# A decoder layer with expert retrieval: shares of the output product at the end of the front, ten ring slots early, attention one head per group

### What is the reference?

```python
def peer(xn, wq, subkeys, u, v):
    ...
    q = (xt @ wq).reshape(t, PEER_HEADS, 2, PEER_DKEY // 2)
    sc = jnp.einsum('thcd,hcnd->thcn', q, subkeys).astype(jnp.float32)
    sv, si = lax.top_k(sc, PEER_TOPK)
    cand = (sv[:, :, 0, :, None] + sv[:, :, 1, None, :]).reshape(t, PEER_HEADS, PEER_TOPK * PEER_TOPK)
    best, bi = lax.top_k(cand, PEER_TOPK)
    ...
    def chunk(args):
        xc, ec, gc = args
        h = jnp.einsum('td,tkd->tk', xc, u[ec])
        a = gc * jax.nn.gelu(h)
        return jnp.einsum('tk,tkd->td', a, v[ec])
...
    mix = jnp.concatenate([rms_norm(conv_out, gn_conv[l]), rms_norm(attn_out, gn_attn[l])], axis=-1)
    h = h + mix @ w_out[l]
    h = h + peer(rms_norm(h, ln2[l]), peer_wq[l], peer_subkeys[l], peer_u[l], peer_v[l])
return rms_norm(h, ln_f)
```

### Which lines change?

- The six `yc` shares of tiles 1 to 3, which lay in groups 1 to 5 of tile 0 (gathers 4 to 23) with their additions, are put into the front: three behind the projections of head 2, three behind the transpose of the first indices.
- Gathers use ring slots 8 and 9 from gather 8 on instead of gather 32 (`GROWN`).
- The front projects three heads for the expert keys instead of five (`FIRST_PS`); the other five come in groups 0, 2, 6, 10 and 14 of tile 0, and the top-k steps of tile 0's heads 3 to 7 come one group later.
- `x2_lo`, the low part of the expert input for `xcat`, comes behind the output of the first indices.
- Tile 1's attention starts in group 0 instead of 6 and takes one head in a group instead of two; its tail, its projections and its first indices come one group later. It uses the plan that tiles 2 and 3 have, which are unchanged.

```diff
-GROWN = 32
+GROWN = 8
...
@@ first_plan
     put(20, "act", "x2_hi")
-    put(START, "dve", "x2_lo")
     for h in range(FIRST_PS):
...
     for n, gap in enumerate((19, 19, 20, 20, 20, 21)):
         put_topk(put, n, gap)
+    put(START, "dve", "x2_lo")
     for n in range(6, 9):
         put_topk(put, n, START)
...
-FIRST_PS = 5
-SHADOW = 6
+FIRST_PS = 3
 AHEAD_GAPS = 8
...
-def second_plan():
...
-    at = SHADOW
...
-    pairs = NBH // 2
-    for k in range(pairs):
-        two = (2 * k, 2 * k + 1)
-        for n in two:
-            dve(at + k, "max", n)
-            act(at + k, 3, "exp", n)
-            pe(at + k + 1, 0, "turn", n)
-            act(at + k + 1, 0, "turned", n)
...
-def later_plan():
+def later_plan(cmp, head):
...
-    pe(-2, 2, "cmp_scores")
-    dve(-2, "cmp_shift")
...
+    pe(cmp, 2, "cmp_scores")
+    dve(cmp, "cmp_shift")
...
     for n in range(NBH):
-        dve(n, "max", n)
-        act(n, 3, "exp", n)
-        pe(n + 1, 0, "turn", n)
-        act(n + 1, 0, "turned", n)
-        pe(n + 1, 1, "values", n)
-        act(n + 1, 1, "value_out", n)
+        dve(head + n, "max", n)
+        act(head + n, 3, "exp", n)
+        pe(head + n + 1, 0, "turn", n)
+        act(head + n + 1, 0, "turned", n)
+        pe(head + n + 1, 1, "values", n)
+        act(head + n + 1, 1, "value_out", n)
...
-    at = NBH
+    at = head + NBH
...
@@ def schedule():
-    first, second, later = first_plan(), second_plan(), later_plan()
+    first, second, later = first_plan(), later_plan(0, 1), later_plan(-2, 0)
...
+    shares = [(t, half) for t in range(1, TILES) for half in range(2)]
+    for k, (t, half) in enumerate(shares):
+        gap = ahead[18 if k < 3 else START]
+        gap["pe"].append((t, ("yc", half)))
+        gap = ahead[(19, 19, 20)[k] if k < 3 else START]
+        names = [s for _, s in gap["dve"]]
+        gap["dve"].insert(names.index((("keys", 0), ("cand", 0), ("place", 0), ("x2_lo",), ("keys", 2), ("cand", 2))[k]) + 1,
+                          (t, ("add_yc", half)))
...
-    for h, group in zip(range(FIRST_PS, PH), (5, 9, 13)):
+    for h, group in zip(range(FIRST_PS, PH), (0, 2, 6, 10, 14)):
         at = GRP * group
...
-        put_topk(put, n, GRP * (4 * (n // 3 - 3) + n % 3) + GRP - 1, GRP, GRP + 1)
+        put_topk(put, n, GRP * (4 * (n // 3 - 3) + 1 + n % 3) + GRP - 1, GRP, GRP + 1)
...
-    for k in range(2, 2 * TILES):
-        at = GRP * (k - 1)
-        inside[0][at + 2]["pe"].append((k // 2, ("yc", k % 2)))
-        inside[0][at + 3]["dve"].append((k // 2, ("add_yc", k % 2)))
```

More of the change, by code:

```diff
@@ L249, in first_plan @@
     return plan
-FIRST_PS = 5
-SHADOW = 6
+FIRST_PS = 3
 AHEAD_GAPS = 8
-def second_plan():
-    plan, put = plan_of(2 * NQ)
-    put(NQ - 2, "act", "x2_place", 0)
-    put(NQ - 1, "act", "x2_place", 1)
-    at = SHADOW
[L267 to L284, removed]
-    pairs = NBH // 2
-    for k in range(pairs):
-        two = (2 * k, 2 * k + 1)
-        for n in two:
-            dve(at + k, "max", n)
-            act(at + k, 3, "exp", n)
-            pe(at + k + 1, 0, "turn", n)
-            act(at + k + 1, 0, "turned", n)
[L293 to L324, removed]
-def later_plan():
+def later_plan(cmp, head):
     plan, put = plan_of(2 * NQ + AHEAD_GAPS)
@@ L343, in dve @@
         put(AHEAD_GAPS + GRP * group + GRP - 1, "dve", *step)
-    pe(-2, 2, "cmp_scores")
-    dve(-2, "cmp_shift")
[L347 to L352, removed]
-    for n in range(NBH):
-        dve(n, "max", n)
-        act(n, 3, "exp", n)
-        pe(n + 1, 0, "turn", n)
-        act(n + 1, 0, "turned", n)
-        pe(n + 1, 1, "values", n)
-        act(n + 1, 1, "value_out", n)
+    pe(cmp, 2, "cmp_scores")
+    dve(cmp, "cmp_shift")
+    act(cmp, 3, "cmp_exp")
+    pe(cmp + 1, 0, "cmp_turn")
+    act(cmp + 1, 0, "cmp_turned")
+    dve(cmp, "cmp_coef")
+    pe(cmp + 1, 1, "cmp_values")
+    dve(cmp + 1, "cmp_out")
+    for n in range(NBH):
+        dve(head + n, "max", n)
[4 more added lines that the diff above has]
+        act(head + n + 1, 1, "value_out", n)
         if n % HEADS == HEADS - 1:
-            dve(n + 1, "branch", n // HEADS)
+            dve(head + n + 1, "branch", n // HEADS)
     for n in range(NBH):
-        pe(n, 2, "scores", n)
-    at = NBH
+        pe(head + n, 2, "scores", n)
+    at = head + NBH
     dve(at + 1, "att_norm")
@@ L414, in schedule @@
     ahead = [{e: [(0, s) for s in gap[e]] for e in engines} for gap in first]
+    shares = [(t, half) for t in range(1, TILES) for half in range(2)]
[6 more added lines that the diff above has]
+                          (t, ("add_yc", half)))
     inside = [[{e: [] for e in engines} for _ in range(NQ)] for _ in range(TILES)]
     rest, put = plan_of(NQ)
-    for h, group in zip(range(FIRST_PS, PH), (5, 9, 13)):
+    for h, group in zip(range(FIRST_PS, PH), (0, 2, 6, 10, 14)):
         at = GRP * group
[L419 to L423, removed]
+        put(at, "pe", "pq", h, 0)
+        put(at + 1, "pe", "pq", h, 1)
+        put(at + 1, "act", "pq_out", h)
         put(at + 2, "pe", "ps", h)
@@ L433, in schedule @@
             inside[0][g][e] += [(0, s) for s in gap[e]]
-    for k in range(2, 2 * TILES):
-        at = GRP * (k - 1)
-        inside[0][at + 2]["pe"].append((k // 2, ("yc", k % 2)))
-        inside[0][at + 3]["dve"].append((k // 2, ("add_yc", k % 2)))
-    late = [(h, GRP * group - 1) for h, group in ((6, 9), (7, 13))]
     for t in range(1, TILES):
         for at, gap in enumerate(second if t == 1 else later):
-            at += (t - 1) * NQ - (0 if t == 1 else AHEAD_GAPS)
+            at += (t - 1) * NQ - AHEAD_GAPS
             for e in engines:
@@ L444, in schedule @@
                     inside[at // NQ][at % NQ][e] += [(t, s) for s in gap[e]]
-    for h, at in late:
-        inside[0][at]["act"].append((0, ("pq_out", h)))
     return ahead, inside
```

### Where does the old version spend its time?

How to read it: one execution, slowest core, us unless ns; L and a number is a source line. 1 busy time by engine, 2 the same in 40 slices (tenths; PEclk the granted TensorE clock), 3 DMA queues, 4 the chain that set the end, 5 groups by cost and what they waited for, 6 DMA issues and landing times.

```text
span 1616.3 us, 18902 instructions
## 1 busy us (share of the span) xinstructions
PE 1223.0 (76%) x6076; PEld 657.4 (41%) x6076; DVE 1165.4 (72%) x3213; ACT 380.6 (24%) x1115; POOL 490.7 (30%) x539
## 2 busy tenths in 40 slices
PE   5999968867777678788676787887776766677665
PEld 5868653444333244444242344444332323332221
DVE  5245587776887777778977778888877777777555
ACT  4223121122221122222221132232121211111110
POOL 1000013332333333323333333333333333333331
PEclk9999978987788878788897787899788687877777
DMA  7342279997999999999999999999999999999995
GB/s 265 107 140 82 106 283 372 416 386 300 406 403 424 423 424 405 394 418 394 414 424 423 424 402 370 388 412 421 407 424 424 423 424 424 422 424 417 423 419 231
DMA packets 89297, 593.48 MB, mean 367 GB/s; under 512 B 10481, under 2 KB 11121, under 8 KB 23281
## 3 DMA queue, kind: packets, MB, share of 16 engines
q0 software_dynamic: 73728, 536.90, 80.4%
q1 hardware_dynamic: 15472, 55.38, 9.3%
HBM read 589.10 MB, written 2.10 MB: 366 GB/s over the span
## 4 chain that ended last, share of the span: by engine, by line
PE 39%; DVE 24%; DMA 23%; issue 10%; POOL 2%; ACT 2%; SPq 0%; POOLq 0%; DVEq 0%; ACTq 0%
DMA ring<-uv_dram,idxq 18%; PE acc L1373 8%; DVE ring L1781 7%; PE wide L1342 6%; PE att_ps L1392 4%; PE turn L1392 4%; PE acc L1124 4%; DMA w_out_sb<-uv_dram,idxq 4%; PE wide L1322 3%; PE wide L1124 3%; POOL ring L859 2%; PE wide L1241 2%; PE wide L1105 1%; DVE w_out_sb L1781 1%; DVE bi L1613 1%
## 5 line engine op out<-in xcount | busy, mean ns | idle before, releaser
L859 POOL DMA_INDIRECT ring<-uv_dram,idxq x416 | 391.3, 941 | 759.4 <-PE acc L1373 616.9
L1392 PE MATMUL turn<-xcat,sel 128*128 128x512 f32 x512 | 228.2, 533 | 239.9 <-DVE ph L1781 220.2
L1373 PE MATMUL acc<-ring 128*32 128x512 f32 x1664 | 319.3, 764 | 16.3 <-DVE ring L1799 16.3
L1781 DVE CUSTOM_DVE_ANT_0 ring<-ring,att_ps 128x1024 f32<-128x1024 f32 x208 | 253.5, 1219 | 97.7 <-DMA ring<-uv_dram,idxq 72.2
L1781 DVE CUSTOM_DVE_ANT_0 ring<-ring,turn 128x1024 f32<-128x1024 f32 x208 | 253.3, 1218 | 66.8 <-DMA ring<-uv_dram,idxq 39.9
L1392 PE MATMUL att_ps<-xcat,sel 128*128 128x512 f32 x512 | 230.7, 539 | 85.6 <-DVE ph L1781 84.8
L1392 PEld LDWEIGHTS turn<-xcat,sel 128*128 128x128 f32 x512 | 94.4, 230 | 417.5 <-DVE ph L1781 368.6
L1060 ACT ACTIVATE sel<-block_cols,one_row 128x128 fp32r<-128x128 f32 x512 | 194.2, 394 | 293.4 <-PE turn L1392 220.4
L1392 PEld LDWEIGHTS att_ps<-xcat,sel 128*128 128x128 f32 x512 | 98.4, 236 | 180.2 <-DVE ph L1781 152.6
L859 POOL DMA_INDIRECT w_out_sb<-uv_dram,idxq x96 | 90.9, 947 | 171.1 <-PE acc L1373 142.0
L1373 PEld LDWEIGHTS acc<-ring 128*32 128x32 f32 x1664 | 61.4, 130 | 153.5 <-issue 103.8
(11 more groups left out here) (262 smaller groups left out, 1603.4 us busy)
## 6 DMA issues: line engine op xcount, KB each, us to landing
stream<-wq_dram SPq DMA_DIRECT2D x52, 512.0 KB, 8.3
stream<-wpack_dram SPq DMA_DIRECT2D x24, 512.0 KB, 4.6
ring<-uv_dram,idxq POOLq DMA_INDIRECT x416, 12.4
w_out_sb<-w_out_dram SPq DMA_DIRECT2D x2, 2048.0 KB, 8.4
xh<-x_dram SPq DMA_DIRECT2D x4, 512.0 KB, 6.5
out_dram<-xn SPq DMA_DIRECT2D x4, 512.0 KB, 11.7
probs<-wpack_dram SPq DMA_DIRECT2D x3, 512.0 KB, 4.5
probsT<-wpack_dram SPq DMA_DIRECT2D x3, 512.0 KB, 3.6
```

The lines of the kernel that those rows point to most:

```text
L859: nc.gpsimd.indirect_dma_start(out=slot(n, slice(0, 2 * D)), out_offset=None, in_=A["uv"], in_offset=bass.IndirectOffsetOnAxis(ap=idxq[:, ...
L1373: ins = nc.tensor.matmul(acc[32 * j:32 * j + 32, half, :], zbuf[:, at:at + 32], slot(n, slice(D + half * 512, D + (half + 1) * 512)), star ...
L1392: ins = nc.tensor.matmul(xb[n % 2][:, half, :], sel[:, n % SELS, :], xcat[:, j // 2, half * 512:(half + 1) * 512], start=True, stop=True)
L1781: v.tensor_tensor_reduce(u, u, xb[n % 2][:, :, :].rearrange("p a d -> p (a d)"), 1.0, 0.0, ALU.mult, ALU.add, ph[:, group % 2, j:j + 1]).t ...
```

### What were the times without the change?

| | |
|---|---|
| median of 3 runs | 1615.1 us (1611.39 to 1616.46) |
| profiled execution, its own time | 1618.06 us |
| span of the profile | 1616.3 us |
| TensorE busy | 1223.0 us (76%) |
| VectorE busy | 1165.4 us (72%) |
| ScalarE busy | 380.6 us (24%) |
| GpSimd busy | 490.7 us (30%) |
| software queue (the gathers) | 536.90 MB, 80.4% of 16 engines |
| mean transfer rate | 367 GB/s |

### Did it help?

About level: a run takes 0.45% more time than it did.

The changed kernel takes 1619.72 us (median of 6 runs, 1615.92 to 1623.66); the kernel before takes 1612.8 us (6 runs, 1610.25 to 1616.46). The ratio is 1.0045, with a 95% interval from 1.0025 to 1.0065: 7 us slower.

The account below looks back on a forecast made before the run. The prediction took the kernel as bound by the indirect transfers of u and v, at 424 GB/s when steady. Gains of 15 + 0.7, about 16 us, less 1 us for tile 1's later indices, gave 1600 us, range 1591 to 1610.

Parts of the forecast that it names:

- the price of the additions: Front, VectorE's chain to the first indices: three additions enter it at an estimated 0.6 us each, half of a 1.23 us pass.
- the 0.7 us: Front: subtraction into xcat (0.96 + 1.23 us plus 0.3 of issue) leaves the first indices' chain, three additions enter; 0.7 us less.
- The shares behind the first indices: Front, TensorE: the other three output-product shares fit before the first gather lands; no cost was counted.
- One group later for tile 1's tail: Tile 1's indices come one group later, which takes 1 us off the gain.
- The gain in tile 0: Tile 0's gather loop: 15 of the 19 us of starved transfers come back; projections and top-k still share these groups.
- four windows of 20 us: Tile 0, 270 to 290, 330 to 350, 370 to 410 us: 8.1 MB less than at 424 GB/s, or 19 us.
- the density at which the 424 was reached: Tile 1's attention during tile 0, thinned to one head a group, said to be the density of the 424 GB/s rate.
- The way to the slower side: Tile 0: overfull groups, VectorE sets the pace, dips spread, queue empty at the tile boundary; 1622 us; chance of slower 0.08.

### Why was the prediction wrong?

The forecast was 1600 us, 15 us under the 1615.1 us known then for the kernel before and 12.8 us under its 1612.8 us of six runs. Measured were 1619.7 us, 6.9 us over it.

**The main cause is a wait in the front, and the forecast had none there.** Three `yc` additions, which the forecast let into VectorE's way to the first indices at "an estimated 0.6 us each", were put directly behind the first top-k steps; the first of them ran for 0.75 us. Together with the 2.5 us of the subtraction into `xcat`, which left that way, the forecast had the indices 0.7 us earlier. But the first addition needs a share of the output product that TensorE issues behind the projection of head 2: the share started only at 209.6 us, when VectorE had been ready at 204.5 us. VectorE stood idle for 8.8 us with the top-k chain of the first indices queued behind it, and the first gather was issued at 231.8 us instead of 225.1 us. With all six additions put behind later top-k steps and nothing else touched, the kernel took 1608.05 us instead of 1619.72; with only the three ahead of the first indices put later, 1608.81 us. By the medians that is 11 to 12 us, by the ratios to the kernel before (1.0045 and 0.9983) 10 us, give or take about 4, so the 8.8 us of the wait are within it. Two kernels with tile 1's tail back in its old place, run in the same rounds and different only in the place of the six additions, took 1615.01 and 1602.7 us, 12.3 us apart. Each of these numbers is more than the 7 us of the outcome. The step that failed is the price of the additions, 0.6 us each and no wait: it took an instruction for its duration where the time of its input sets its end.

The rule behind it is in the Trainium skill, TensorE: Matmul & The Clock Gate, "Step-by-step: what each phase is for", which says that matmuls stay in program order and only weight loads are pulled ahead. The trace agrees: the 32 matmuls of the projection take 3.74 us from 206.05 us, and the share comes only behind them.

Even without the wait the 0.7 us weren't there. With the additions later, VectorE needs 20.5 us from the start of the top-k to the cast of the indices, and 20.4 us in both traces of the kernel before. The subtraction had filled time in which VectorE now waits 0.63 us for TensorE to turn the indices, and three additions add some 0.66 us each.

**The shares behind the first indices were said to fit on TensorE before the first gather lands.** All three took 13.1 us from 231.2 us on, to 244.3 us. In the kernel before, the first gather had landed at most 8.9 us after its issue (225.1 us, first dot product at 234.0 us), which here would be near 241 us. The first dot product came at 248.7 us, 17.4 us behind the cast of the indices (9.4 us before). Of these 8.0 us the waits of two additions for their shares are 3.6 us (3.28 and 0.34); the other 4.4 us are the subtraction and three additions that now stand there, for with all additions later it is still 13.8 us. The forecast put both at nothing. That step was wrong too, but no run shows that it costs time: with only the first three additions moved the ratio to the kernel before was the same (0.9983) as with all six, to within 2 to 3 us. A likely reason, not tested, is that the first gathers had been issued meanwhile.

**One group later for tile 1's tail was priced at 1 us; it costs about 5.** The forecast looked only at when tile 1's indices are needed. What counted was what else the tail moves: the projection of tile 1's fourth head came into tile 0's last group, where ScalarE also places the new `xcat`, and the tanh that the group's last step waits for ran 4.7 us after its input was there. With the tail one group earlier the changed kernel took 1615.01 us instead of 1619.72, and with the additions also later 1602.7 us instead of 1608.05: 4.7 and 5.4 us by the medians. By the ratios to the kernel before, each taken on its own chip, it is 5 and 9 us, give or take 4 to 5. The last four gathers of tile 0 took 15.2 to 17.8 us in the five traces with the late tail and 10.7 to 10.8 us in the five with the early one. Over gathers 64 to 160 the difference shrinks to about 3 us on average (260.8 us in five traces against 257.7 us in the three early ones that have the new front), so how the 5 us divide between the boundary and what lies ahead of it stays open. So does the part of the fourth head's projection in it, which no run moved alone.

**The gain in tile 0 came, near the size that was forecast.** The forecast read 19 us of missing transfers from four windows of 20 us and expected 15 back. A second trace of the kernel before has 18 us in the same windows, so the dips belong to the schedule; the changed kernel has 6 us in them. From the first to the 65th dot product it takes 173.9 us instead of 187.7 and 185.3 us, up to the 113th 15 to 18 us less. With attention at two heads a group again (and tile 1's tail early with it) the first stretch takes 181.1 us, with the two ring slots late again 178.4 us: 7.2 and 4.5 us of the gain. What is left, 0 to 2 us, goes to the shares, the projections and the rest of the change, which no run tested by themselves. With both faults mended, the additions later and the tail back, the kernel takes 1602.7 us, 0.9925 (0.9897 to 0.9953) of the kernel before: by the ratio 12 us (8 to 17), in reach of the forecast.

One reading behind this step was wrong all the same. The forecast called one head of attention a group "the density at which the 424 was reached", from the window of 480 to 560 us of the kernel before. That window holds gathers 88 to 119, behind tile 1's attention and ahead of tile 2's, and no matmul of attention. Where the kernel before does have one head a group, from 600 to 760 us, it moves 383 to 419 GB/s. That one head a group can go with a full rate in tile 0 is shown only by the changed kernel, with 424 GB/s from 330 to 350 and from 390 to 410 us; that the forecast was right there was in part luck.

**The way to the slower side that was named was not the one that came.** It was that top-k, projections and a head of attention in every group would spread the dips over tile 0, with 1622 us. The time was near, the reason wrong: gathers 0 to 112 are 15 to 18 us shorter than before (296.0 us against 313.9 and 311.0 us). Only its second half, a loss at the tile boundary, was there, and not by tile 1's later indices but by ScalarE's order.

By the medians, with the additions later and the tail back the kernel is 11.1 us under the kernel before (1602.7 against 1613.8 us in the same rounds), the late tail adds 5.4 us and the front's waits 11.7 us. That this comes near the 6.9 us measured is no check, as the same medians are subtracted from one another. A check is that the two causes are worth the same in either order: the front 11.7 us with the late tail and 12.3 us with the early one, the tail 4.7 us with the waits and 5.4 us without.

### What carries over to other kernels?

Work that is moved into the idle time of one engine has a consumer on another. Before placing the consumer, find on the producer's in-order queue when its result is there, and put the consumer behind what can run until then. A schedule shifted by one group must be checked against what stands still in the groups it moves into, on every engine and not only on the one whose indices are awaited. Compare stretches between the same pieces of work, not spans: here the two profiled executions had the slower kernel 2 us shorter. And count a stretch from where its own chain begins: the indices that seemed 1.7 us early came from a top-k that began 1.7 us early, and a second trace of the unchanged kernel had the same.

### What did the runs show of the hardware?

Transfers of 1 MB by indirect gathers have a ceiling near 424 GB/s in every kernel here. In windows of 20 us between 250 and 1590 us, those with a full DMA share (1.00 or more) have a median of 422 to 423 GB/s in each of the ten traces, and none moved more than 427. A full share alone is no proof of the full rate, as single windows with it moved as little as 393. The ceiling is the same with eight slots as with ten: with the two ring slots late, the window of 270 to 290 us moved 422 GB/s.

From gather 176 to the end all ten traces take 872 to 877 us, whatever was changed ahead. That evenness was unexpected beside the spread of whole executions: the same program took from 1606.3 to 1620.1 us. In the two programs that were traced twice, the executions part by up to 5 us in tiles 0 and 1, where TensorE, VectorE and ScalarE wait for one another, and by at most 1 us in the part that the transfers bound.
